# Choosing the experts of gathered tokens two units at a time, from 112 candidate pairs

**Profiler page.** One profiled execution on the slowest core, in us unless ns is written; L12 is line 12 of the kernel. 1 busy time (PEld: TensorE's weight loads), 2 busy tenths in 40 slices (PEclk: granted clock), 3 DMA queues, 4 the chain that ended last, 5 costly groups with the idle time before them and its releaser, 6 DMA issues.

```text
span 1526.6 us, 17009 instructions
## 1 busy us (share of the span) xinstructions
PE 1335.9 (88%) x5906; PEld 943.2 (62%) x5906; DVE 1174.5 (77%) x2515; ACT 203.2 (13%) x320; POOL 660.4 (43%) x548
## 2 busy tenths in 40 slices
PE   8999989999999999346999995689999999999900
PEld 6787754788888888344444442578888854444400
DVE  5836346778888898899976867969898787765788
ACT  4233010211201021100000000321011010000010
POOL 2244101141434355501656555025565655665672
PEclk9999999999999999655999998579999999999955
DMA  6411423376888899901999999239999999999996
GB/s 228 144 56 55 175 76 113 109 232 226 318 344 337 324 348 413 403 3 56 357 413 414 413 414 413 81 126 365 413 402 413 414 413 414 413 414 413 411 343 218
DMA packets 118276, 444.15 MB, mean 291 GB/s; under 512 B 11568, under 2 KB 24368, under 8 KB 101808
## 3 DMA queue, kind: packets, MB, share of 16 engines
q0 software_dynamic: 73728, 268.47, 45.5%
q1 hardware_dynamic: 43888, 173.56, 29.3%
q10 hardware_dynamic: 576, 1.05, 0.2%
HBM read 440.93 MB, written 2.10 MB: 290 GB/s over the span
## 4 chain that ended last, share of the span: by engine, by line
DVE 28%; PE 27%; DMA 24%; POOL 9%; issue 6%; DVEq 5%; ACT 1%; SPq 0%; ACTq 0%; POOLq 0%
DMA big<-in_peer_v_dram,idx 16%; PE ps L1173 15%; DMA big<-in_peer_u_dram,idx 7%; PE ps L1190 7%; DVE y L1025 6%; DVE big L1004 4%; POOL big L525 4%; POOL big L535 4%; DVE ohi L1050 2%; DVEq L1055 2%; DVE pool_mem L1074 1%; DVE wr L1049 1%; PE ps L1332 1%; DVE work L887 1%; DVE work L1038 1%
## 5 line engine op out<-in xcount | busy, mean ns | idle before, releaser
L525 POOL DMA_INDIRECT big<-in_peer_u_dram,idx x256 | 298.9, 1167 | 585.8 <-DVE dots L1004 466.5
L1025 DVE SCALAR_TENSOR_TENSOR y<-big,wgt,y 128x1024 f32<-128x1024 f32 x256 | 328.2, 1282 | 60.8 <-DMA big<-in_peer_v_dram,idx 56.3
L1004 DVE CUSTOM_DVE_ANT_0 big<-big,xh 128x1024 f32<-128x1024 f32 x256 | 311.6, 1223 | 78.2 <-DMA big<-in_peer_u_dram,idx 58.0
L535 POOL DMA_INDIRECT big<-in_peer_v_dram,idx x256 | 300.6, 1174 | 119.9 <-issue 66.5
L1173 PE MATMUL ps<-xT,big 128*128 128x256 f32 x1024 | 223.8, 379 | 0.0
L1226 PE MATMUL ps<-big,pool_mem 128*128 128x512 f32 x512 | 222.3, 592 | 0.0
L1173 PEld LDWEIGHTS ps<-xT,big 128*128 128x128 f32 x1024 | 194.5, 190 | 26.4
L1226 PEld LDWEIGHTS ps<-big,pool_mem 128*128 128x128 f32 x512 | 97.3, 190 | 122.5 <-issue 122.5
L1386 PE MATMUL ps<-ohi,wr 128*128 128x64 f16 x1024 | 73.8, 241 | 90.2 <-DVEq L1055 90.2
L1386 PEld LDWEIGHTS ps<-ohi,wr 128*128 128x128 f16 x1024 | 64.7, 125 | 100.2 <-issue 100.2
L1226 PE MATMUL ps<-y,pool_mem 128*128 128x512 f32 x256 | 115.3, 604 | 0.8 <-DVEq L1150 0.8
(11 more groups left out here) (214 smaller groups left out, 1252.2 us busy)
## 6 DMA issues: line engine op xcount, KB each, us to landing
big<-u_pairs_dram SPq DMA_DIRECT2D x32, 1024.0 KB, 8.1
big<-v_pairs_dram SPq DMA_DIRECT2D x32, 1024.0 KB, 8.0
y<-u_pairs_dram SPq DMA_DIRECT2D x16, 1024.0 KB, 7.9
xT<-u_pairs_dram SPq DMA_DIRECT2D x16, 1024.0 KB, 8.1
y<-v_pairs_dram SPq DMA_DIRECT2D x16, 1024.0 KB, 8.0
xT<-v_pairs_dram SPq DMA_DIRECT2D x16, 1024.0 KB, 8.0
big<-in_w_in_dram SPq DMA_DIRECT2D x24, 512.0 KB, 5.6
pool_mem<-in_peer_w_q_dram SPq DMA_DIRECT2D x12, 1024.0 KB, 7.4
```

Source lines behind the costliest of these rows:

```text
L525: nc.gpsimd.indirect_dma_start(urow[n % RING], None, peer_u2, bass.IndirectOffsetOnAxis(ap=idx[:, u, e:e + 1], axis=0)).then_inc(s_u[n % R ...
L535: nc.gpsimd.indirect_dma_start(vrow[n % RING], None, peer_v2, bass.IndirectOffsetOnAxis(ap=idx[:, u, e:e + 1], axis=0)).then_inc(s_v[n % R ...
L1004: V.tensor_tensor_reduce(out=urow[n % RING], in0=urow[n % RING], in1=xh[:, u // PH * D:(u // PH + 1) * D], scale=1.0, scalar=0.0, op0=ALU. ...
L1025: V.scalar_tensor_tensor(acc_rows[t], vrow[n % RING], wgt[:, u % 2, e:e + 1], acc_rows[t], ALU.mult, ALU.add).then_inc(s_vadd, 1)
```

**Starting point.**

- median of 3 runs: 1530.93 us (1529.35 to 1531.51)
- profiled execution: time, span: 1528.73 us, 1526.6 us
- busy: TensorE matmul, VectorE, GpSimd, ScalarE: 88%, 77%, 43%, 13% of the span
- moved: 444.15 MB, 291 GB/s in the mean
- dot product of a u row, adding of a v row on VectorE: 1223 ns, 1282 ns, 256 of each
- lookup comparison (L944): one unit, four units: 425 ns, 1225 ns
- lookup product (L947): one unit, four units: 425 ns, 1226 ns
- chain that ended last, by engine: VectorE 28%, TensorE 27%, DMA 24%, GpSimd 9%

**Task.**

```python
q = (h @ w_q).reshape(b, s, PEER_HEADS, 2, PEER_KEY_DIM)
scores = jnp.einsum('bshpd,hpnd->bshpn', q, sub_keys)          # 2 x 128 scores
top_s, top_i = lax.top_k(scores, PEER_TOPK)                    # 16 of each half
cand_s = top_s[..., 0, :, None] + top_s[..., 1, None, :]       # 256 pairs
cand_i = top_i[..., 0, :, None] * PEER_N_KEYS + top_i[..., 1, None, :]
...
best_s, best_pos = lax.top_k(cand_s, PEER_TOPK)
expert_idx = jnp.take_along_axis(cand_i, best_pos, axis=-1)
gates = jax.nn.softmax(best_s.astype(jnp.float32), axis=-1)
...
act = jax.nn.gelu(jnp.einsum('td,ted->te', xt, u_tab[it]), approximate=False)
return jnp.einsum('te,ted->td', gt * act, v_tab[it])
```

**Patch.** Gathered units are chosen from the same 112 pairs as the dense ones, with the same position arithmetic. Units 0 and 1 are still chosen alone; the others come in twos, the pair 2k and 2k + 1 sharing one position step and one lookup, ahead of row 32k - 14 (rows 18, 50, 82, 114, 146, 178 and 210). Each unit of a pair still has its own three top-16 searches. Some small buffers now share memory: the picks with the position scratch, the row sums with the statistics.

```diff
--- before.py
+++ after.py
@@ -35,8 +35,8 @@
     units = []
     if n == 0:
         units.append(1)
-    if n % TOPK == 2 and n // TOPK + 2 < GUNITS:
-        units.append(n // TOPK + 2)
+    if n % (2 * TOPK) == TOPK + 2 and n // TOPK + 1 < GUNITS:
+        units.append(n // TOPK + 1)
     if n >= 8 and (n - 8) % 3 == 0 and (n - 8) // 3 < DENSE // P * PH:
         units.append(GUNITS + (n - 8) // 3)
     return units
@@ -311,7 +311,7 @@
         grid = sb("grid", [P, NK, 4], f16)
         table = sb("table", [P, TOPK, TOPK], bf16)
         work = sb("work", [P, 512])
-        lookg = work[:, 0:256].bitcast(bf16)
+        lookg = work[:, :].bitcast(bf16)
         alpha_ident = ohi[:].rearrange("p b q c n t -> p (b q c n t)")[:, 0:2 * P].bitcast(f32)
         eqi = [work[:, 256 * k:256 * k + 256].bitcast(f16).rearrange("p (q n t) -> p q n t", q=2, t=4)
                for k in range(2)]
@@ -325,12 +325,12 @@
         mv = sb("mv", [P, 8, 2])
         nw = sb("nw", [P, 4, 8])
         top = sb("top", [P, 2, TOPK])
-        topi = sb("topi", [P, BATCH + 1, 2, TOPK], u32)
-        pos = sb("pos", [P, BATCH + 1, TOPK], u32)
+        topi = sb("topi", [P, BATCH + 2, 2, TOPK], u32)
+        pos = sb("pos", [P, BATCH + 2, TOPK], u32)
         posab = sb("posab", [P, BATCH, 2, TOPK], u32)
         topb = sb("topb", [P, BATCH, 2, TOPK, 4], bf16)
         posb = sb("posb", [P, BATCH, 2, TOPK], bf16)
-        pick = sb("pick", [P, 2, TOPK])
+        pick = posab[:, 0:2].bitcast(f32)
         best = sb("best", [P, GUNITS, TOPK])
         idx = sb("idx", [P, GUNITS, TOPK], i32)
         negmax = sb("negmax", [P, GUNITS])
@@ -340,7 +340,7 @@
         wgt = sb("wgt", [P, 2, TOPK])
         sel = sb("sel", [P, 2, 2, PH, TOPK])
         gated = sb("gated", [P, 2 * PH, TOPK])
-        dsum = sb("dsum", [P, 2 * PH])
+        dsum = mv[:].rearrange("p a b -> p (a b)")
         selT = sb("selT", [P, 2, DENSE], f16)
         pieces = sb("pieces", [P, DENSE // 4, PIECES, 4], f16)
@@ -890,46 +890,39 @@
                 fence()
                 V.max_index(index[:, 8:16], values[:, 8:16], spare)
 
-            def choose(scores, values, slot, pruned):
-
-                cand = work[:, 0:PAIRS if pruned else 256]
+            def choose(scores, values, slot):
+
+                cand = work[:, 0:PAIRS]
                 spare = work[:, 256:512]
                 for p in range(2):
                     top16(scores[:, p, :], top[:, p, :], topi[:, slot, p, :], spare[:, p * NK:(p + 1) * NK])
                 fence()
-                for a0, a1, width in ((0, WIDE, TOPK), (WIDE, TOPK, WIDE)) if pruned else ((0, TOPK, TOPK),):
+                for a0, a1, width in ((0, WIDE, TOPK), (WIDE, TOPK, WIDE)):
                     c = a0 * TOPK
                     a = top[:, 0, a0:a1].unsqueeze(2).broadcast_to([P, a1 - a0, width])
                     bb = top[:, 1, 0:width].unsqueeze(1).broadcast_to([P, a1 - a0, width])
                     V.tensor_tensor(cand[:, c:c + (a1 - a0) * width].rearrange("p (a b) -> p a b", b=width), a, bb,
                                     ALU.add)
                 fence()
-                top16(cand, values, pos[:, slot, :], spare[:, 0:cand.shape[-1]])
-                fence()
-
-            def positions():
-
-                p = posb[:, 0, :, :]
-                V.tensor_scalar(posab[:, 0, 0, :], pos[:, BATCH, :], 4, None, ALU.logical_shift_right)
-                V.tensor_scalar(posab[:, 0, 1, :], pos[:, BATCH, :], 15, None, ALU.bitwise_and)
-                fence()
-                V.tensor_copy(p, posab[:, 0])
-
-            def pruned_positions():
-
-                a, b = posb[:, :, 0, :], posb[:, :, 1, :]
-                posf = posab[:, :, 1, :].bitcast(f32)
-                V.tensor_scalar(posab[:, :, 0, :], pos[:, 0:BATCH, :], 4, None, ALU.logical_shift_right)
-                V.tensor_scalar(posab[:, :, 1, :], pos[:, 0:BATCH, :], 2, None, ALU.logical_shift_right)
-                fence()
-                V.scalar_tensor_tensor(a, posab[:, :, 1, :], float(WIDE - WIDE * WIDE), posab[:, :, 0, :],
+                top16(cand, values, pos[:, slot, :], spare[:, 0:PAIRS])
+                fence()
+
+            def positions(slots):
+
+                n = slots.stop - slots.start
+                a, b = posb[:, 0:n, 0, :], posb[:, 0:n, 1, :]
+                posf = posab[:, 0:n, 1, :].bitcast(f32)
+                V.tensor_scalar(posab[:, 0:n, 0, :], pos[:, slots, :], 4, None, ALU.logical_shift_right)
+                V.tensor_scalar(posab[:, 0:n, 1, :], pos[:, slots, :], 2, None, ALU.logical_shift_right)
+                fence()
+                V.scalar_tensor_tensor(a, posab[:, 0:n, 1, :], float(WIDE - WIDE * WIDE), posab[:, 0:n, 0, :],
                                        ALU.add, ALU.max)
                 fence()
                 V.tensor_scalar(posf, a, float(WIDE), float(WIDE * (TOPK - WIDE)), ALU.mult, ALU.add)
                 fence()
                 V.scalar_tensor_tensor(posf, a, float(TOPK), posf, ALU.mult, ALU.min)
                 fence()
-                V.tensor_tensor(b, pos[:, 0:BATCH, :], posf, ALU.subtract)
+                V.tensor_tensor(b, pos[:, slots, :], posf, ALU.subtract)
 
             def look_up(slots, mem, chosen):
 
@@ -953,48 +946,51 @@
                     V.tensor_tensor(chosen(s), e[:, 2 * s:2 * s + 2, 0, :], e[:, 2 * s:2 * s + 2, 1, :], ALU.add)
                 fence()
 
-            def choose_gathered(u):
-                t, h = divmod(u, PH)
-                if t == 0 and h < TILE0:
-                    dve.wait_ge(s_sc0, h + 1)
-                elif t == 0:
-                    dve.wait_ge(s_sc, 2 * (h - TILE0) + 2)
-                else:
-                    dve.wait_ge(s_sc, 2 * PH)
-                choose(S4[:, t, 2 * h:2 * h + 2, :], best[:, u, :], BATCH, False)
-                positions()
-                look_up(slice(BATCH, BATCH + 1), lookg, lambda s: pick[:])
-                V.scalar_tensor_tensor(idx[:, u, :], pick[:, 0, :], float(NK), pick[:, 1, :],
-                                       ALU.mult, ALU.add).then_inc(s_idx, 1)
-                V.tensor_scalar(negmax[:, u:u + 1], best[:, u, 0:1], -1.0, None, ALU.mult).then_inc(s_best, 1)
+            def choose_gathered(u, n):
+
+                for v in range(u, u + n):
+                    t, h = divmod(v, PH)
+                    if t == 0 and h < TILE0:
+                        dve.wait_ge(s_sc0, h + 1)
+                    elif t == 0:
+                        dve.wait_ge(s_sc, 2 * (h - TILE0) + 2)
+                    else:
+                        dve.wait_ge(s_sc, 2 * PH)
+                    choose(S4[:, t, 2 * h:2 * h + 2, :], best[:, v, :], BATCH + v - u)
+                slots = slice(BATCH, BATCH + n)
+                positions(slots)
+                look_up(slots, lookg, lambda s: pick[:, s])
+                V.scalar_tensor_tensor(idx[:, u:u + n, :], pick[:, 0:n, 0, :], float(NK), pick[:, 0:n, 1, :],
+                                       ALU.mult, ALU.add).then_inc(s_idx, n)
+                V.tensor_scalar(negmax[:, u:u + n], best[:, u:u + n, 0], -1.0, None, ALU.mult).then_inc(s_best, n)
 
             def choose_dense(n):
                 i, a = divmod(n, 2)
                 h = HEAD_ORDER[i]
                 dve.wait_ge(s_sc, 2 * i + 2)
-                choose(S4[:, GATHERED + a, 2 * h:2 * h + 2, :], gated[:, a * PH + h, :], n % BATCH, True)
+                choose(S4[:, GATHERED + a, 2 * h:2 * h + 2, :], gated[:, a * PH + h, :], n % BATCH)
                 fence().then_inc(s_chosen, 1)
                 if n % BATCH == BATCH - 1:
-                    pruned_positions()
+                    positions(slice(0, BATCH))
                     look_up(slice(0, BATCH), lookd,
                             lambda s: sel[:, s % 2, :, HEAD_ORDER[(n - BATCH + 1 + s) // 2], :])
 
...
@@ -1116,7 +1112,7 @@
             residual(1, 0)
             residual(1, 1)
             first_norm(1)
-            choose_gathered(0)
+            choose_gathered(0, 1)
             residual(2, 0)
             residual(2, 1)
             first_norm(2)
@@ -1127,7 +1123,7 @@
             for n in range(ROWS + LAG):
                 for c in chosen_before(n) if n < ROWS else ():
                     if c < GUNITS:
-                        choose_gathered(c)
+                        choose_gathered(c, 1 if c == 1 else 2)
                     else:
                         choose_dense(c - GUNITS)
                 if n == 54:
```

More of the change, by code:

```diff
@@ L982, in dense_offsets @@
             def dense_offsets():
-                V.tensor_copy(dsum[:], gated[:, :, 0])
+                V.tensor_copy(dsum, gated[:, :, 0])
                 fence()
-                V.tensor_tensor(gated[:], gated[:], dsum[:].unsqueeze(2).broadcast_to([P, 2 * PH, TOPK]),
+                V.tensor_tensor(gated[:], gated[:], dsum.unsqueeze(2).broadcast_to([P, 2 * PH, TOPK]),
                                 ALU.subtract).then_inc(s_off, 1)
@@ L990, in dense_gates @@
```

(8 more changed lines are left out.)

**Estimate beforehand.** VectorE was taken to bound rows 0 to 80, DMA the stretches between the gate rounds and before the end. Of 16 us saved ahead of the first gate round 10 arrive, later savings add about 1: 1520 us, range 1510 to 1530.

**Effect.** Run time went up by 0.81%.

The kernel with the change takes 1544.45 us (median of 9 runs, 1541.71 to 1546.58); the kernel before, run beside it, 1532.04 us (median of 10). The ratio is 1.0081, 95% interval 1.0071 to 1.0092: slower by 12.4 us. The profiled execution of the change, 1548.09 us with a span of 1546.1 us, is slower than each of the nine; that of the kernel before, 1528.73 us, is faster than each of its ten. So the two traces are 19.5 us apart and the medians 12.4. The trace of the change is 2.5 us late at the first addition of the residual (238.23 against 235.73 us), ahead of every instruction that the change touches; those 2.5 us are not its doing.

What follows compares the result with a forecast made beforehand.

Steps and rivals of the forecast that it cites:

- The searches and the shared lookup save 3 us a pair: Each pair of gathered units: cheaper searches, 0.75 us a unit, and one shared lookup, about 1.4 us a pair, together 3 us.
- 21 were forecast: Whole kernel: the savings of 3 us a pair take 21 us off VectorE's work.
- VectorE is nearly always the limit from row 0 to row 80: Gathered rows 0 to 80: the rest waits for VectorE, busy 53 of 60 us in 500 to 560 us; transfers have slack.
- the 10 us that were to arrive there: First gate round, row 80: of 16 us saved on VectorE ahead of it, 10 were let arrive.
- the first one-hots were put near 637 us: Start of the first gate round: TensorE, idle since about 620 us, gets its first one-hots near 637 us.
- Unit 6 leaves the stretch ahead of row 80, another 9.8 us: Unit 6 moves from row 66 to row 82, where DMA limits, taking 9.8 us of VectorE out ahead of row 80.
- Between the gate rounds and near the end transfers are saturated, so whatever VectorE does there is hidden: Between the gate rounds, DMA share 1.02 and VectorE busy 44 of 60 us, and before the end: savings there are hidden.
- TensorE's second half follows the first and shifts with it: After the first gate round: the second gate round, TensorE's second half and the tail shift with it; later savings add about 1 us.
- The way named for the other side: A pair holds VectorE 16.7 us, six row buffers of each ring fill, DMA-limited stretches lengthen: 1537 us; chance of slower 0.08.

**Why the prediction was wrong.**

The forecast was 1520 us (range 1510 to 1530), faster with a chance of 0.80; measured were 1544.45 us against 1532.04.

**The main cause of the outcome** is that two units are chosen in one piece at the rows 18, 50, 82, and on in steps of 32, and not how much work a choice is. With the same instructions and every pair moved 16 rows earlier the kernel took 1528.85 us (ratio to before 0.9993, 0.9983 to 1.0002). With the pairs left at their rows, but the searches of their first unit moved 16 rows ahead, it took 1529.55 us (0.9986, 0.9976 to 0.9995). The kernel before with nothing changed but the rows, so that two units of 9.7 us each stood together, took 1559.45 us (1.0181). In the stretches where the pairs stand the rate of the transfers fell: from 250 to 242 GB/s in rows 8 to 32, from 349 to 326 in rows 81 to 96 and from 382 to 365 in rows 140 to 194. Every kernel here ends when the same 444 MB have been moved.

**"The searches and the shared lookup save 3 us a pair": right, but off the path.** A pair took 16.7 us and two single choices 19.5. VectorE's busy time fell from 1174.5 to 1157.3 us, 17 us where 21 were forecast. But with 112 candidates and one unit at a time at the old rows the kernel took 1532.34 us (1.0005), and with all of the saving, each pair split in two pieces over the old rows, 1529.55 us (0.9986). So 18 us less of VectorE bring 2 at best. **The step that failed** is "VectorE is nearly always the limit from row 0 to row 80", and with it the 10 us that were to arrive there. It was read from VectorE's busy time of 53 in 60 us beside a DMA share of 0.85. A lead of VectorE meets fixed dates there: the first dense choice at row 8 waits for scores from TensorE and ScalarE, and the first weights at row 32 wait for ScalarE's exp. In the run with the pairs 16 rows earlier, row 32 was reached 10 us ahead of the kernel before and VectorE then sat 9.8 us in that second wait. A small misreading beside it: the first one-hots were put near 637 us; in the trace of before VectorE starts them at 639.1.

**"Unit 6 leaves the stretch ahead of row 80, another 9.8 us": true of VectorE, worth about 1 us at the gate round.** Its removal shows (between rows 52 and 68 the change makes up 8 us). But from 560 us on the transfers are full; the prediction said so and still let 10 of its 16 us arrive. In the run with units 2 and 3 chosen alone at their old rows and unit 6 moved as in the change, row 66 came 10.7 us ahead of the kernel before and row 79 only 1.2 us ahead, with 412 and 413 GB/s and a DMA share of 1.02 from 560 to 640 us in the two traces. And the same rule moved unit 2 from row 2 to row 18, which was not entered. At row 2 the choice had stood in front of a wait of 4.9 us for the first dense scores; without it the wait was 15.9 us, and the choice came on top at row 18. Undoing this pair alone gave 1541.28 us, 3 to 4 us of the loss. Row 80, forecast 10 us earlier, came at 719.4 in place of 714.0 us.

**"Between the gate rounds and near the end transfers are saturated, so whatever VectorE does there is hidden": it was true of savings, not of longer pieces.** VectorE frees the row buffers that the gathers fill, and a pair two rows behind the first gate round costs transfer rate: in rows 81 to 96 the rate was 349 GB/s before (one unit chosen at row 82), 326 with the pair at row 82, 378 with no choice there at all.

**"TensorE's second half follows the first and shifts with it": wrong by a new stall.** In the second act round TensorE fills four PSUM banks that VectorE empties between rows. With the pair at row 178 two of VectorE's gated products stood 24.3 us apart and TensorE waited 8.9 us; before it never waited there. Choosing units 10 to 13 alone at their old rows removed the wait and brought the kernel to 1535.83 us, 7 to 9 us of the loss. Together with the first pair that is about the size of the whole; the two were not undone in one run, so that their shares add is not shown.

**The way named for the other side,** "a pair holds VectorE 16.7 us in one piece, the rings fill, transfers stop", with 1537 us and a chance of 0.08 of being slower, was close to what happened and far too small in chance. It had the fall of the transfer rate, but neither TensorE's stall nor the lost filling of the wait at row 8. And it laid the cost on the length of the piece wherever it stands. Length does count: with pieces of 19.5 us at the same rows the kernel took 1559.45 us, 15 more than with 16.7. But the same pieces of 16.7 us 16 rows earlier cost nothing in sum: 6 us more lost in the second act round, where TensorE waited 2.9 us, and as much gained elsewhere.

The Trainium skill, Perfetto Trace Analysis, section Optimization Strategy, says that kernels can have several regimes whose most-contended engine differs, and that they may then be improved by interleaving. These runs agree in part: which rows the choices share with the dense choices, the gate rounds and the act round moved the kernel between 1528.85 and 1544.45 us with the instructions unchanged. But no placement brought more than 2.4 us against the kernel before.

Open: how much of the loss is the pair at row 82 alone, and how much the one at row 146. Neither was tried by itself. With units 10 to 13 undone 5 us remain; the lost transfer time of that run, length x (1 - rate/414 GB/s) of each stretch, is 4.9 us above the kernel before in rows 8 to 32 and 4.1 in rows 81 to 96, and 2.9 below it in rows 32 to 66.

**What to carry to other kernels.**

When a change merges or moves work of an engine that other engines live on, list every new place of that work and ask of each place what the engine would be waiting for there, and who waits for it; a saving in one place and a new piece in another don't cancel by their durations. Where all variants move the same bytes at a rate that saturates, cut both traces at the same step of the work and compare the lost transfer time of each stretch; first ask how far the profiled executions lie from their medians. Where the transfers are already full, a lead of an engine is worth nothing, and is not to be entered at a discount. And keep a cheap control: a run with only the order changed tells at once whether the arithmetic or the schedule made the time.

**What was not expected of the hardware.**

Nothing in the instruction times: five searches over 112 candidates took 0.26 to 0.28 us each and over 256 0.41 to 0.43, as in the rows of before. Not expected was how much the place of one long piece of VectorE is worth: with the same instructions the kernel took 1544.45, 1529.55 or 1528.85 us. And a lead of 10.7 us of VectorE at row 66 shrank to 1.2 us within 13 rows while the transfers stood at 413 GB/s. That the time from 240 us to the last added row, less the lost transfer time, is 998.7 to 999.9 us in all eight kernels is no finding: it follows from the same bytes and says that the traces were cut alike.
